# The modulation sums of the projection stage as columns: the piece as weights and a column of ones moving

**Profiler page.** One profiled execution on the slowest core, in us unless ns is written; L12 is line 12 of the kernel. 1 busy time (PEld: TensorE's weight loads), 2 busy tenths in 40 slices (PEclk: granted clock), 3 DMA queues, 4 the chain that ended last, 5 costly groups with the idle time before them and its releaser, 6 DMA issues.

```text
span 3464.3 us, 47955 instructions
## 1 busy us (share of the span) xinstructions
PE 3313.5 (96%) x16936; PEld 2694.6 (78%) x16936; DVE 2050.6 (59%) x2412; ACT 1557.1 (45%) x2011; POOL 758.1 (22%) x653
## 2 busy tenths in 40 slices
PE   7999599999999589999999999999999999999996
PEld 4888478777777468888888888888888888888885
DVE  3667477777777655555555555555555555555766
ACT  3333376666666233434434444344344444343442
POOL 0222345555555200000000000000000000000656
PEclk9999799999999789999999999999999999999998
DMA  7455633333333355665655665656656556566783
GB/s 249 161 181 169 197 104 105 111 113 102 115 105 102 136 171 178 211 204 184 215 194 196 196 195 202 207 181 207 209 179 218 189 199 207 181 211 213 249 278 128
DMA packets 345320, 619.59 MB, mean 179 GB/s; under 512 B 18307, under 2 KB 113571, under 8 KB 343203
## 3 DMA queue, kind: packets, MB, share of 16 engines
q1 hardware_dynamic: 331012, 577.54, 49.3%
q0 software_dynamic: 10080, 36.97, 4.6%
q10 hardware_dynamic: 4160, 4.19, 0.4%
HBM read 544.59 MB, written 74.07 MB: 179 GB/s over the span
## 4 chain that ended last, share of the span: by engine, by line
PE 58%; DVE 2%; issue 2%; ACT 1%; POOL 1%; DMA 1%; POOLq 0%; ACTq 0%; DVEq 0%
PE ps_b L2006 28%; PE ps_a L2006 27%; PE ps_et L1947 2%; ACT w_hi L1374 1%; DVE w_lo L1377 1%; DVE hid L1887 1%; POOL rstd L1703 0%; PE ps_i L1937 0%; DVE stats L1834 0%; DMA xg<-tok_scr,index 0%; POOL tile L1709 0%; DMA spare<-res_scr,index_near 0%; POOL tile L1707 0%; POOL spare L1707 0%; POOL spare L1709 0%
## 5 line engine op out<-in xcount | busy, mean ns | idle before, releaser
L1377 DVE TENSOR_TENSOR w_lo<-raw,w_hi 128x2048 fp32r<-128x2048 f32 x384 | 898.3, 2340 | 957.7 <-ACT w_hi L1374 957.7
L1374 ACT ACTIVATE w_hi<-raw 128x2048 fp32r<-128x2048 f32 x384 | 735.8, 1916 | 1260.9 <-PE ps_a L2006 670.3
L1775 POOL DMA_INDIRECT res_scr<-y,index_out x30 | 68.2, 2272 | 1589.9 <-DVE y L1828 1471.7
L2006 PE MATMUL ps_b<-w_hi,xt_hi 128*128 128x512 f32 x1024 | 402.7, 393 | 0.0
L2006 PE MATMUL ps_a<-w_hi,xt_hi 128*128 128x512 f32 x1024 | 400.2, 391 | 0.1
L2006 PE MATMUL ps_b<-w_hi,xt_lo 128*128 128x512 f32 x1024 | 399.3, 390 | 0.0
L2006 PE MATMUL ps_b<-w_lo,xt_hi 128*128 128x512 f32 x1024 | 399.2, 390 | 0.0
L2006 PE MATMUL ps_a<-w_hi,xt_lo 128*128 128x512 f32 x1024 | 398.8, 389 | 0.0
L2006 PE MATMUL ps_a<-w_lo,xt_hi 128*128 128x512 f32 x1024 | 398.3, 389 | 0.0
L1077 DVE TENSOR_TENSOR pt_lo<-ps_pt,pt_hi 128x512 fp32r<-128x512 f32 x320 | 217.7, 685 | 112.7 <-ACT pt_hi L931 111.4
L924 ACT ACTIVATE prob<-ps_s,neg_max 128x641 f32<-128x641 f32 x256 | 202.9, 794 | 89.4 <-DVE neg_max L1063 88.4
(11 more groups left out here) (265 smaller groups left out, 6162.1 us busy)
## 6 DMA issues: line engine op xcount, KB each, us to landing
raw<-in_moe_w SPq DMA_DIRECT2D x192, 2048.0 KB, 8.0
k_in<-kt_scr SPq DMA_DIRECT2D x64, 384.0 KB, 4.1
first_ring<-in_ada_w SPq DMA_DIRECT2D x22, 1024.0 KB, 10.7
qt_scr<-first_ring SPq DMA_DIRECT2D x16, 1024.0 KB, 3.9
q_in<-qt_scr SPq DMA_DIRECT2D x64, 256.0 KB, 3.6
v_in<-v_scr SPq DMA_DIRECT2D x64, 192.0 KB, 3.4
kt_scr<-late SPq DMA_DIRECT2D x16, 512.0 KB, 4.1
xa_in<-in_x SPq DMA_DIRECT2D x16, 512.0 KB, 3.7
```

The lines of the kernel that those rows point to most:

```text
L1374: eng.activation(self.w_hi[b][:], src, ACT.Copy).then_inc(self.w_hi_done, 1)
L1377: eng.tensor_tensor(self.w_lo[b][:], src, self.w_hi[b][:].bitcast(F32), ALU.subtract).then_inc(self.w_lo_done, 1)
L1775: pool.indirect_dma_start(scratch["res"], bass.IndirectOffsetOnAxis(ap=index_out[s][:], axis=0), y[:, s, :], None, compute_op=ALU.add).the ...
L2006: last = pe.matmul(acc[:, s, :], x[:, k0 + k, rows], w[b][:, k, :], start=(first and k == 0 and i == 0), stop=(stop and k == KH - 1 and i ...
```

**Old kernel.**

| | before |
|---|---|
| time, median of 3 runs | 3466.37 us (3466.09 to 3466.57) |
| time of the profiled execution | 3466.29 us |
| its span in the profile | 3464.3 us |
| mean granted clock of TensorE | 0.978 |
| TensorE busy over the span | 3313.5 us (96%) |
| VectorE busy | 2050.6 us (59%) |
| ScalarE busy | 1557.1 us (45%) |
| GpSimd busy | 758.1 us (22%) |
| the 32 matmuls of `sum_ada` | 377 ns each, from 94.1 to 377.2 us |
| the 16 additions of `finish_mod` | 402 ns each, from 103.5 to 382.7 us |

**Computes.**

```python
silu_c = jax.nn.silu(c)
silu_cc = jax.nn.silu(c_ctx)
mod = silu_c @ ada_w[i] + ada_b[i]          # c: (1, 1024), ada_w[i]: (1024, 6144)
mod_c = silu_cc @ ada_w[i] + ada_b[i]
sh1, sc1, g1, sh2, sc2, g2 = jnp.split(mod[:, None, :], 6, axis=-1)
u = x * (1 + sc1) + sh1
y, yc = windowed_sink_gqa(u, uc, attn_w_qkv[j], attn_sink[j], attn_w_o[j], cos, sin, need_ctx)
x = layer_norm(DEEPNORM_ALPHA * x + g1 * y, ln1_g[i], ln1_b[i])
f = expert_choice_ffn(x * (1 + sc2) + sh2, moe_router[i], moe_w1[i], moe_w3[i], moe_w2[i])
x = layer_norm(DEEPNORM_ALPHA * x + g2 * f, ln2_g[i], ln2_b[i])
```

**Change tried.** A modulation piece is summed by two matmuls of another form: each takes a 128 x 128 block of `ada_sum` as weights and moves the single column of ones, so that 256 sums come out as two columns of 128 partitions, not as one row of 256 on one partition. The bias of all 4096 values is loaded once, as 32 rows of 128, in front of the first ring load; it is turned by one transpose and copied to `bias_col` in step 1. `finish_mod` adds a 128 x 2 block. After the last piece all 32 columns are turned back by one transpose, copied to `mod_rows` and stored once. The last piece's addition moves to the beginning of the last step; the single store comes behind the last store of K. The load of the bias and the store of a piece in each step are gone, and so are `mod_bias` and `mod_out`.

```diff
--- before.py
+++ after.py
@@ -99,6 +99,7 @@
     NB = 2
     NBLK = d.QKV // BANK
     MC = 4 * d.D // d.NT
+    NR, PR = 4 * d.D // P, MC // P
     EC = BANK // 2
     NA, NW = 2 * d.D // EC, d.QKV // EC
     EB, ES = 4, 6
@@ -152,8 +153,10 @@
         mod_t = sb("mod_t", [P, 2, d.KD, 2])
         zero = sb("zero", [P, P])
         ada_sum = sb("ada_sum", [P, MC])
-        mod_bias = [sb(f"mod_bias{b}", [1, MC]) for b in range(2)]
-        mod_out = sb("mod_out", [1, MC])
+
+        mod_rows = sb("mod_rows", [NR, P])
+        bias_col = sb("bias_col", [P, NR])
+        mod_col = sb("mod_col", [P, NR])
         ps_m = psum("ps_m", [P, BANK])
         ps_x = psum("ps_x", [P, d.KD, P])
         ps_q = psum("ps_q", [P, d.QKV])
@@ -171,6 +174,7 @@
         q_stored, k_stored, v_stored = sem("q_stored"), sem("k_stored"), sem("v_stored")
         ada_loaded, ada_added, mod_summed = sem("ada_loaded"), sem("ada_added"), sem("mod_summed2")
         mod_ready, mod_stored = sem("mod_ready2"), sem("mod_stored2")
+        mod_turned = sem("mod_turned")
         zeroed, pads_stored = sem("zeroed"), sem("pads_stored")
         block = ctx.enter_context(nc.Block())
 
@@ -222,6 +226,7 @@
 
             sp.dma_start(c_in[:, 0, :], io["c"][0].rearrange("(p k) -> p k", k=d.KD)).then_inc(c_loaded, 16)
             sp.dma_start(c_in[:, 1, :], io["c_ctx"].rearrange("(p k) -> p k", k=d.KD)).then_inc(c_loaded, 16)
+            sp.dma_start(mod_rows[:], io["ada_b"][0, 2 * d.D:6 * d.D].rearrange("(r p) -> r p", p=P)).then_inc(bias_loaded, 16)
             sp.dma_start(mod, io["ada_b"][0:1, 0:2 * d.D].broadcast_to([2, 2 * d.D])).then_inc(bias_loaded, 16)
             for i, (kind, n) in enumerate(SEQ):
                 if i >= ES:
@@ -239,18 +244,17 @@
             for table in ("cos", "sin"):
                 sp.dma_start(const[table][:], io[table].rearrange("(t p) h -> p t h", p=P)).then_inc(tables_loaded, 16)
 
-            def load_ada(n, b):
+            def load_ada(n):
 
                 if isinstance(n, int) and n == 0:
                     sp.wait_ge(w_lo_done, NW)
                 wait(sp, ada_added, d.KD * n)
                 cols = bass.ds(2 * d.D + n * MC, MC)
                 sp.dma_start(ada_raw, ada[:, :, cols]).then_inc(ada_loaded, 16)
-                sp.dma_start(mod_bias[b][:], io["ada_b"][0:1, cols]).then_inc(ada_loaded, 16)
-
-            def store_mod(n):
-                sp.wait_ge(mod_ready, n + 1)
-                sp.dma_start(scratch["mod"][0:1, bass.ds(2 * d.D + n * MC, MC)], mod_out[:]).then_inc(mod_stored, 16)
+
+            def store_mod():
+                sp.wait_ge(mod_ready, d.NT + 2)
+                sp.dma_start(scratch["mod"][0, 2 * d.D:6 * d.D].rearrange("(r p) -> r p", p=P), mod_rows[:]).then_inc(mod_stored, 16)
 
             def store_pads():
                 sp.wait_ge(zeroed, 1)
@@ -265,7 +269,7 @@
                 if isinstance(s, int) and s == S0:
                     store_pads()
                 if in_range(s - 1) and is_latent(s - 1):
-                    load_ada(s - 1 - S0, 1 - b)
+                    load_ada(s - 1 - S0)
                 t = s - 2
                 if in_range(t) and is_latent(t):
                     lt = t - S0
@@ -276,13 +280,14 @@
                     sp.wait_ge(lo_done, block_count(t, 1))
                     sp.dma_start(scratch["qt"][bass.ds(lt, 1)].rearrange("t p (r h) n -> (t p) r h n", h=2),
                                  qt_out.bitcast(F32)).then_inc(q_stored, 16)
-                    store_mod(lt)
                     sp.wait_ge(lo_done, block_count(t, 2))
                     sp.dma_start(scratch["kt"][:, :, :, bass.ds((lt + 1) * P, P)], kt_out.bitcast(F32)).then_inc(k_stored, 16)
             run(sp, step, ahead=1)
+            store_mod()
             sp.wait_ge(pads_stored, 64)
-            for s in (q_stored, k_stored, v_stored, mod_stored):
+            for s in (q_stored, k_stored, v_stored):
                 sp.wait_ge(s, 16 * d.NT)
+            sp.wait_ge(mod_stored, 16)
 
         @block.gpsimd
         def _(pool):
@@ -379,7 +384,7 @@
                 dve.tensor_tensor(wqkv_lo[:, :, cols], ring[HOME[i]], wqkv_hi[:, :, cols].bitcast(F32),
                                   ALU.subtract).then_inc(w_lo_done, 1)
 
-            dve.wait_ge(bias_loaded, 16)
+            dve.wait_ge(bias_loaded, 32)
             for n in range(NA):
                 cols = first_cols(n)
                 dve.wait_ge(first_summed, n + 1)
@@ -447,29 +452,43 @@
 
             def add_ada(n):
 
-                dve.wait_ge(ada_loaded, 32 * (n + 1))
+                dve.wait_ge(ada_loaded, 16 * (n + 1))
                 dve.tensor_scalar(ada_sum[:], ada_raw[:, 0, :], const["c_act"][:, 0, 0:1], None, ALU.mult).then_inc(ada_added, 1)
                 for k in range(1, d.KD):
                     dve.wait_ge(ada_added, d.KD * n + k)
                     dve.scalar_tensor_tensor(out=ada_sum[:], in0=ada_raw[:, k, :], scalar=const["c_act"][:, 0, k:k + 1],
                                              in1=ada_sum[:], op0=ALU.mult, op1=ALU.add).then_inc(ada_added, 1)
 
-            def finish_mod(n, b):
+            def finish_mod(n):
+                dve.wait_ge(mod_ready, 1)
                 dve.wait_ge(mod_summed, n + 1)
-                wait(dve, mod_stored, 16 * n)
-                dve.tensor_tensor(mod_out[:], ps_m[0:1, 0:MC], mod_bias[b][:], ALU.add).then_inc(mod_ready, 1)
+                cols = bass.ds(PR * n, PR)
+                dve.tensor_tensor(mod_col[:, cols], ps_m[:, 0:PR], bias_col[:, cols], ALU.add).then_inc(mod_ready, 1)
+
+            def move_bias():
+                dve.wait_ge(mod_turned, 1)
+                dve.tensor_copy(bias_col[:], ps_m[:, BANK // 2:BANK // 2 + NR]).then_inc(mod_ready, 1)
+
+            def move_mod():
+                dve.wait_ge(mod_turned, 2)
+                dve.tensor_copy(mod_rows[:], ps_m[0:NR, BANK // 2:BANK // 2 + P]).then_inc(mod_ready, 1)
 
             def step(s, b):
                 t = s - 1
+                last = isinstance(s, int) and s == S1 + 1
+                if last:
+                    finish_mod(d.NT - 1)
                 for n in range(NBLK):
+                    if n == 2 and last:
+                        move_mod()
                     if n != 1 and in_range(s - 2):
                         split_lo(s - 2, n, b)
                     if in_range(t) and n in blocks(t):
                         rotate(t, n)
                     if n == 0 and in_range(s - 2):
                         split_lo(s - 2, 1, b)
-                    if n == 1 and in_range(s - 2) and is_latent(s - 2):
-                        finish_mod(s - 2 - S0, b)
+                    if n == 1 and in_range(s - 2) and is_latent(s - 2) and not last:
+                        finish_mod(s - 2 - S0)
                     if n == 1 and in_range(t) and is_latent(t):
                         add_ada(t - S0)
                     if n == 0 and in_range(s):
@@ -483,6 +502,7 @@
                 if isinstance(s, int) and s == 1:
                     for m in range(3, NW):
                         convert_lo(m)
+                    move_bias()
             run(dve, step)
 
         @block.tensor
@@ -549,11 +569,26 @@
 
             def sum_ada(n):
                 pe.wait_ge(ada_added, d.KD * (n + 1))
-                wait(pe, mod_ready, n)
-                pe.matmul(ps_m[0:1, 0:MC], const["ones"][:], ada_sum[:], start=True, stop=True).then_inc(mod_summed, 1)
+
+                pe.wait_ge(mod_ready, n + 1)
+                for r in range(PR):
+                    last = pe.matmul(ps_m[:, r:r + 1], ada_sum[:, r * P:(r + 1) * P], const["ones"][:], start=True, stop=True)
+                last.then_inc(mod_summed, 1)
+
+            def turn_bias():
+                pe.wait_ge(bias_loaded, 32)
+                pe.transpose(ps_m[:, BANK // 2:BANK // 2 + NR], mod_rows[:], const["ident"][0:NR, 0:NR]).then_inc(mod_turned, 1)
+
+            def turn_mod():
+                pe.wait_ge(mod_ready, d.NT + 1)
+                pe.transpose(ps_m[0:NR, BANK // 2:BANK // 2 + P], mod_col[:], const["ident"][:]).then_inc(mod_turned, 1)
 
             def step(s, b):
+                if isinstance(s, int) and s == 1:
+                    turn_bias()
                 for n in range(NBLK):
+                    if n == 2 and isinstance(s, int) and s == S1 + 1:
+                        turn_mod()
                     if in_range(s - 2):
                         turn_heads(s - 2, n, b)
                     if in_range(s - 1) and n in blocks(s - 1):
```

**Predicted.** The prediction took TensorE to bound the kernel where the change acts. Its terms, 0.6 for the sums, 0.4 at the start and -0.3 at the last sum, gave about +0.7 us: 3467.0 us, range 3463.5 to 3470.0 us.

**Effect.** New time over old: 0.9984, so close to no change.

| | before | after |
|---|---|---|
| time, median of 20 runs | 3465.68 us (3460.91 to 3467.54) | 3460.85 us (3458.47 to 3462.64) |
| ratio | | 0.9984, 95% interval 0.9978 to 0.9990 |
| span of the profiled execution | 3464.3 us | 3459.0 us |
| first sum of a piece | 94.06 us | 94.77 us |
| step, from one sum to the next, in the loop | 19.33 us | 19.05 us |

The kernel became faster by 4.8 us in the medians, 0.16% by the ratio, with an interval of 0.10 to 0.22%. The forecast was +0.7 us and no difference beyond 0.2%.

What follows compares the result with a forecast made beforehand.

Steps and rivals of the forecast that it cites:

- TensorE bounds the stage.: From 80 to 360 us TensorE is always busy at full clock, VectorE about 70%; only TensorE's time counts there.
- The old sum occupies TensorE for 2 x 0.21 = 0.42 us.: Each of 16 piece sums: two passes of 256 columns at 0.21 us, its one-column weight load 0.08 us.
- the sum of the prediction: All terms over the kernel together: 0.6 + 0.4 - 0.3, about +0.7 us.
- The new sum takes 0.44 to 0.52 us, 0.02 to 0.10 us more than the old.: Each piece sum: four 128-column loads at 0.11 to 0.13 us; over 16 sums +0.3 to +1.6 us.
- The high end, 0.13 us: Upper price of each of a new sum's four loads, taken from eight transposes in 1.03 us.
- VectorE's addition gets shorter under TensorE.: Each 0.40 us addition shrinks by perhaps 0.3 us, hidden except in the last sum, about -0.3 us.
- One more transfer costs 0.4 us at the start.: One more transfer issued ahead of the first ring load, where such an issue takes 0.34 us: +0.4 us.
- The transfers do not bound; the single store hides in that of K.: Fifteen stores and sixteen bias loads vanish without gain; the 16 KB store at the end costs at worst +0.3 us.
- Slower if the four pairs do not overlap.: Rival for each new sum: load-and-matmul pairs cost 0.28 us each, 1.12 against 0.42 us, +11 us, 3478 us; slower 0.04.

**Why the prediction was wrong.**

**Main cause.** Nearly all of the 4.8 us comes from TensorE. A group of matmuls whose weights have one column stood among groups whose weights have 128, and at both changes the next weight load was late, with 0.17 and 0.44 us of idle time on the load side ahead of it: each piece cost 0.26 us more than its passes. The new form has weights of 128 columns, as its neighbours have, and the step of the loop, from one piece's sum to the next, fell from 19.33 to 19.05 us. With 128 columns of ones in the old form, and nothing else changed, the step fell to 19.07 us and the time to 3459.3 us, against 3466.3 us; with 96 columns to 19.05 us and 3459.5 us; with 64 it stayed at 19.33 us, and the time, 3463.7 us, can't be told from the kernel before (ratio 0.9993, 0.9981 to 1.0004). 16 pieces at 0.27 us are 4.3 us; how that adds up to the measured 4.8 us stands at the end of this section. The columns of the weights are also the partitions that the sum is written to, and no run parts the two.

The Trainium skill, TensorEngine Tiling (Array Packing), section Key Properties, has a rule that bears on it: "Changing tiling mode (not just tile) drains the TensorE". Its section Available Configurations lists forms of 128, 64 and 32 columns. If the mode follows the width of the weights, 64 columns are another mode than 128, and 96 are not, and the runs agree: 19.33 us with 64, 19.05 us with 96. That it is this drain, and not another bar to loading ahead, no row says by itself: a row gives the width and not the mode. The rows show that loads wait without a reason in the profile at the two changes of width and nowhere else in the step.

**"TensorE bounds the stage."** Right. It was busy in all of the stretch from 200 to 300 us before and after, and the saving of each step, 0.27 us, reached the stage's end: the last sum came 3.55 us earlier although the first came 0.7 us later.

**"The old sum occupies TensorE for 2 x 0.21 = 0.42 us."** This is the step that failed. It priced what the passes stream, and that was right: with the row sum made twice the step grew by 0.43 us. It put what the change of width costs around them at nothing. With 128 columns of ones in the old form the distances shrank by 0.10 us ahead of the sum, 0.08 us behind it and 0.06 us behind the turn of the heads, and the step by 0.26 us on average. The trace of the kernel before showed it: the heads started 0.52 us behind the sum and not 0.42, and the weight loads of the sum and of the heads began together with their matmuls, with 0.17 and 0.44 us of idle time of the load side put down to issue, where most other loads begin some 0.1 to 0.2 us ahead and none has such idle time. With the missing 0.26 us the sum of the prediction would have been +0.7 - 16 x 0.26 = -3.5 us.

**"The new sum takes 0.44 to 0.52 us, 0.02 to 0.10 us more than the old."** Right as a price, at its low end: with each column sum made twice the step grew by 0.45 us, 0.11 us a pair. The high end, 0.13 us, divided by eight a duration that runs to the end of the last of eight transposes; the next wide group starts 0.87 us behind their start, 0.11 us for each. Over 16 sums the bounds give +0.3 to +1.6 us; the sum of the prediction took 0.6 us, below their middle, without a reason, which decided nothing. The Trainium skill, TensorE: Matmul & The Clock Gate, section LDWEIGHTS (loading the stationary operand), gives a load of P columns P / 1.2 ns; for 128 columns that is an estimate of 107 ns, and the measured 0.11 us from one pair to the next agrees; the trace's duration of one such load is longer, 0.19 us. So the two forms of the sum cost nearly the same, 0.43 and 0.45 us where they are made twice; in place, with 128 columns in both, the step is 19.07 us with the old and 19.05 us with the new. The new form wins by its width.

**"VectorE's addition gets shorter under TensorE."** Right: 402 ns became 149 ns, and it shows only at the last sum, whose wait for VectorE fell from 0.46 to 0.21 us.

**"One more transfer costs 0.4 us at the start."** Right for the issue: the first load of the ring was issued 0.47 us later. That it reached the first sum is not shown. That sum started 0.7 us later, at 94.77 us against 94.06, but in other kernels with the old start it stood at 94.62 and 94.79 us.

**"The transfers do not bound; the single store hides in that of K."** Right: with a load and a store of 1 KB for each of the 16 pieces put back the changed kernel took 3460.2 us at 19.05 us a step, and the single store ended 0.2 us behind K's. That attention began 4.1 us earlier and not 3.4 us, as K's last store did, is not the change's doing: from that issue to attention's first load 5.99 us passed before and 5.31 us after, but 5.27 us with the old transfers and 64 or 128 columns of ones.

**"Slower if the four pairs do not overlap."** They did: 0.37 us in place, and a load starts 0.11 us ahead of the group's first matmul.

What is left open is how the 4.3 us of the steps become 4.8 us. The shorter last wait adds 0.25 us, and the later start takes up to 0.7 us. Between the profiled executions attention began 4.1 us earlier; it gave 0.8 us back (its last residual store came 3.3 us earlier), and the experts, from there to the end, won 2.0 us. Neither stage has any change in its code, and the other traces show that the experts vary by themselves: they took 2295.0 us before and 2293.0 us after, and between 2291.8 and 2296.4 us in the six other kernels. With 64 columns of ones the median was 2.9 us lower at an unchanged step. So 3 us of a difference between two medians can come from elsewhere, and the times of one kernel spread over 4 us after and 7 us before. The step, which is the same to 0.02 us in 13 of 13 repetitions before and after, is what shows the cause; the time alone would not.

**What to carry to other kernels.**

Where TensorE bounds, a small matmul with few weight columns between full-width ones costs its passes and some 0.26 us more, in FP32 and at full clock as measured here, for loads that aren't pulled ahead into it and out of it. Give it wide weights, as here by ones of 96 or 128 columns with one row of the result used, or put the narrow ones together, since a second narrow one behind the first paid only 0.43 us for its passes. A difference of a few microseconds in 3460 is best read from the steps of the trace, as the medians of kernels with the same step differed by 3 us. In a trace look for a weight load that starts together with its matmul while the others start ahead, and price a group by the distance from its start to the next group's, not by its own passes.

**What the runs showed of the hardware.**

- The price of narrow weights is a jump between 64 and 96 columns: the step was 19.33 us with 1 and with 64, 19.05 with 96 and 19.07 with 128.
- In FP32 a pair of a 128-column load and a one-column matmul costs 0.11 us in a row of such pairs, and a pass of 256 moving columns 0.21 us.
- The start of the stage varies. In the traces with 128 and 96 columns of ones the first sum stood at 90.72 and 91.43 us, with a granted clock of 1.00 from 60 to 70 us; in the six others at 94.06 to 94.79 us, with 0.87 to 0.96 there. Of the two levels, 1.2 and 2.4 GHz, the six had some of that stretch at the lower. Both early ones are among the fastest executions of their kernels; whether the start belongs to the kernel or to the execution is open.
